# Moving the two sets of transposes of an expert block between the two halves of its gate and up products

## The edit

On TensorE the first half of the gate and up products comes first, then the transposes of the hidden rows, then those of the gathered rows, then the second half and the down products. On ScalarE and VectorE the halves of the hidden rows are taken ahead of those of the gathered rows. Nothing else differs.

```diff
@@ ScalarE, body of a step
                         hi(*now, 0)
+                    hidden_hi(i, u, k)
                     rows_hi(i, u, k)
-                    hidden_hi(i, u, k)
                     if now:
                         hi(*now, 1)
                     result(i, u, k)
@@ VectorE, body of a step
                         lo(*now, 0)
+                    hidden_lo(i, u, k)
                     rows_lo(i, u, k)
-                    hidden_lo(i, u, k)
                     if now:
                         lo(*now, 1)
                     hidden(i, u, k)
@@ TensorE, body of a step
                     slot = last_slot[0] = slot_of(i, u, 1, k)
+                    gate_up(i, u, k, slot, 0)
+                    turn_hidden(i, u, k)
                     turn_rows(i, u, k)
-                    turn_hidden(i, u, k)
-                    gate_up(i, u, k, slot, 0)
                     gate_up(i, u, k, slot, 1)
                     down(i, u, k, before)
```

## What the kernel has to compute

```python
def step(acc, blk):
    tok, w, e = blk
    xb = h_pad[tok]
    hid = jax.nn.silu(xb @ w_gate[e]) * (xb @ w_up[e])
    return acc.at[tok].add((hid @ w_down[e]) * w[:, None]), None
...
shared = (jax.nn.silu(h @ ws_gate) * (h @ ws_up)) @ ws_down
return shared + routed[:t]
```

## Where the time went without the edit

| | |
|---|---|
| median of 3 runs | 1759.24 us (1757.55 to 1760.77) |
| the profiled execution: its time, its span | 1755.08 us, 1753.1 us |
| TensorE matmul busy (PE) | 1572.6 us, 90% |
| TensorE weight load busy (PEld) | 1257.2 us, 72% |
| VectorE busy (DVE) | 979.2 us, 56% |
| ScalarE busy (ACT) | 801.7 us, 46% |
| GpSimd busy (POOL) | 342.1 us, 20% |
| split of one weight piece: ScalarE L1802, VectorE L1873 | 1927 ns, 2287 ns, 156 times each |
| split of half a block's gathered rows: ScalarE L1822, VectorE L1891 | 590 ns, 683 ns, 136 times each |

### One profiled run, no edit

The page is one execution under the profiler, slowest core; times in us unless marked ns, Lnnn a source line. Parts: engine busy times, 40 slices in busy tenths (PEclk is TensorE's granted clock), DMA queues, the critical chain, the costliest instruction groups (busy, mean ns, idle before and its releaser), DMA issues. The chain is left out here.

```text
span 1753.1 us, 29266 instructions
## 1 busy us (share of the span) xinstructions
PE 1572.6 (90%) x7478; PEld 1257.2 (72%) x7479; DVE 979.2 (56%) x1260; ACT 801.7 (46%) x1056; POOL 342.1 (20%) x312
## 2 busy tenths in 40 slices
PE   4898999967998979999996879999999999999946
PEld 2787888833776768888875768887887878888732
DVE  2526832223564552332436766688676688767738
ACT  3415721144454412222212156677676688667701
POOL 1000000000000000000000124455454445444420
PEclk9898999967998989999997989999999999999969
DMA  9212021225124222333421377698798799878557
GB/s 353 80 54 78 11 77 61 83 78 165 58 73 143 77 71 73 96 97 106 170 97 57 134 280 255 228 363 321 266 336 305 264 373 362 289 263 300 201 195 319
DMA packets 114795, 316.13 MB, mean 180 GB/s; under 512 B 34158, under 2 KB 36462, under 8 KB 106024
## 3 DMA queue, kind: packets, MB, share of 16 engines
q1 hardware_dynamic: 94872, 281.01, 45.3%
q0 software_dynamic: 19856, 34.26, 5.4%
HBM read 309.93 MB, written 43.37 MB: 202 GB/s over the span
## 5 line engine op out<-in xcount | busy, mean ns | idle before, releaser
L1873 DVE TENSOR_TENSOR mlo<-wraw,mhi 128x2048 fp32r<-128x2048 f32 x156 | 354.7, 2287 | 105.8 <-ACT mhi L1802 105.6
L1802 ACT ACTIVATE mhi<-wraw 128x2048 fp32r<-128x2048 f32 x156 | 298.5, 1927 | 80.8 <-issue 79.3
L229 DVE TENSOR_TENSOR wlo<-raw,whi 128x2048 fp32r<-128x2048 f32 x51 | 116.5, 2291 | 269.4 <-ACT whi L221 269.2
L221 ACT ACTIVATE whi<-raw 128x2048 fp32r<-128x2048 f32 x51 | 97.2, 1912 | 321.2 <-PE PS L236 298.2
L234 PE MATMUL PS<-mhi,xT_hi 128*128 x544 | 220.2, 405 | 0.0
L236 PE MATMUL PS<-mlo,xT_hi 128*128 x544 | 213.8, 393 | 0.0
L235 PE MATMUL PS<-mhi,xT_lo 128*128 x544 | 212.7, 391 | 0.0
L234 PE MATMUL PS<-hT_hi,whi 128*128 128x512 f32 x416 | 166.0, 399 | 22.1 <-PEq L839 7.7
L235 PE MATMUL PS<-hT_hi,wlo 128*128 128x512 f32 x416 | 165.0, 397 | 0.0
L236 PE MATMUL PS<-hT_lo,whi 128*128 128x512 f32 x416 | 164.4, 395 | 0.0
L1783 POOL DMA_INDIRECT y_dram<-ysb,slotcur x68 | 124.5, 1831 | 139.9 <-ACT ysb L1839 134.0
(11 more groups left out here) (360 smaller groups left out, 2919.7 us busy)
## 6 DMA issues: line engine op xcount, KB each, us to landing
wraw<-in_w_exp_gate_dram SPq DMA_DIRECT2D x104, 512.0 KB, 5.6
wraw<-in_w_exp_up_dram SPq DMA_DIRECT2D x104, 512.0 KB, 7.2
wraw<-in_w_exp_down_dram SPq DMA_DIRECT2D x52, 1024.0 KB, 7.9
raw<-in_w_in_dram SPq DMA_DIRECT2D x36, 1024.0 KB, 5.4
wmr<-in_w_mod_dram SPq DMA_DIRECT2D x32, 512.0 KB, 4.2
yb<-y_dram SPq DMA_DIRECT2D x8, 2048.0 KB, 22.8
wm<-in_w_mod_dram SPq DMA_DIRECT2D x8, 1024.0 KB, 12.2
raw<-in_w_branch_gla_dram SPq DMA_DIRECT2D x4, 1024.0 KB, 4.9
```

What stands on the lines that cost most here:

```text
L221: act.activation(whi[:, i % NSPLIT], raw[:, i % NRAW], ACT.Copy).then_inc(hi_done, 1)
L229: dve.tensor_tensor(wlo[:, i % NSPLIT], raw[:, i % NRAW], whi[:, i % NSPLIT].bitcast(F), ALU.subtract)\
L1802: act.activation(mhi[:, s, :], wraw[:, s], ACT.Copy).then_inc(mhi_done[pc], 1)
L1873: dve.tensor_tensor(mlo[:, s, :], wraw[:, s, :], mhi[:, s, :].bitcast(F), ALU.subtract).then_inc(mlo_done[pc], 1)
```

## Forecast, written ahead of the run

TensorE was taken as all but the bound in the expert stage. Counting 10 us off for the down products' waits and 1 us for filling gave 1759 - 11 = 1748 us, between 1742 and 1757, chance of faster 0.82.

## On the chip

Change in run time: -1.3%.

The changed kernel takes 1735.96 us (median of 4 runs, 1731.65 to 1737.93), the kernel before 1758.82 us (median of 4 runs, 1757.55 to 1760.77). The ratio is 0.9866, 95% interval 0.9844 to 0.9888: faster by 1.3%, or 22.9 us, which is twice the 11 us that were forecast.

A forecast was written before the change was run, and what follows sets the result against it.

The forecast's parts named there:

- what the wait was for: Expert stage, TensorE ahead of the down products: 19 waits, 11.8 us, for VectorE's low half of the transposed hidden rows.
- that the order removes nearly all of it: Ahead of the down products: the low half ends about 1.28 us sooner, more than the longest wait of 1.2 us.
- the size of that term: TensorE's waits ahead of the down products: most of the 11.8 us goes, counted as 10 us.
- the term for filling the pipeline: TensorE's one 8.3 us wait for hidden rows during filling: up to 2.7 us out, counted as 1 us.
- what ScalarE waited for: ScalarE in the expert stage: 56.0 us of waits for weights that land late, without TensorE stopping.
- The feared other side: Blocks with new weights: ScalarE and VectorE wait 2.7 us longer, losing 0.3 us in 52 blocks: 1764 us; slower 0.06.

The follow-up runs named there:

- the repetition: The changed kernel run again with no edit, beside the kernel before on one chip: 1738.48 us, ratio 0.9891 (0.9874 to 0.9907).

## Looking back

### Why the time fell by twice the forecast

**The main cause.** In each step TensorE's down products need the transposed hidden rows split into a high and a low half. In the kernel before, VectorE split the gathered rows of a later block (two low halves, 1.28 us) ahead of the low half of these hidden rows (0.42 us). In 20 of 65 blocks the low half of the hidden rows came late, each time with the gathered rows' just ahead of it on VectorE, and the down products started 0.26 us after its end. With nothing but these two swapped on VectorE, and ScalarE and TensorE as before, the kernel took 1737.1 us against 1758.3 us, the whole gain; the changed kernel took 1738.5 us on the same chip. In 19 of those 20 blocks the down products then started on time, and in one 0.09 us late.

**Why just these 20 blocks.** They are the blocks that come first in a pass of the loop (a pass holds two) and bring new weights. Ahead of the first weight split of such a block ScalarE is idle for 1.34 to 3.65 us. In the stalled block shown below (ScalarE, VectorE):

```profile
1202.48 1.92 ACT L1802 ACTIVATE mhi<-wraw 128x2048 fp32r<-128x2048 f32 x1 [1.88 <-issue]
1204.43 2.29 DVE L1873 TENSOR_TENSOR mlo<-wraw,mhi 128x2048 fp32r<-128x2048 f32 x1 [1.51 <-ACT mhi L1802]
```

"issue" means that the profile shows nothing that the engine waited for. What fills the time is ScalarE's own sequencer, the part that issues its instructions: it turned the loop and read table entries. These two of its four look-ups lie in the idle time (ns of the shortest, median and longest; first and last start in us):

```profile
L1489 ACTq TENSOR_LOAD <-blktab x2: 300/308/317, 1200.8 to 1201.4; - x2
```

Its last record ends at 1202.43, and the split starts 0.05 us later. From there VectorE does its weight split, the gathered rows and the hidden rows one behind the other, and the down products start 6.04 us after ScalarE's split began; in all 20 blocks it is 6.03 to 6.07 us. The other blocks that come first in a pass bring no new weights, and none of them is late. The swap on VectorE takes 1.28 us out of this chain.

**Right: what the wait was for.** The profile put these waits down to the copy of the results on ScalarE. The prediction took them for waits on the hidden rows' low half, from two times in one block (end at 1208.26, start at 1208.52). The swap on VectorE alone removed them.

**Right: that the order removes nearly all of it.** The prediction argued that the low half moves forward by 1.28 us and that the longest wait row was 1.2 us. By the starts of the matmuls the longest wait was 1.34 us, so the margin was not there, but only that one block lay above 1.28 us. With the whole change, 21.1 us of loss in the 65 blocks fell to 1.1 us.

**Wrong, the failed step: the size of that term.** The prediction counted 10 us for these waits, taken from the 11.8 us that the wait rows show as TensorE's idle time from 1050 to 1650 us (12.9 us in all 65 blocks). The waits cost 21.1 us, and 20.0 of them went. A stalled block of the kernel before and an undisturbed one show why (TensorE; last gate and up matmul, first and second down matmul):

```profile
1207.26 0.39 PE L236 MATMUL PS<-mlo,xT_hi 128*128 x1
1208.52 0.49 PE L234 MATMUL PS<-mhi,hT_hi 128*128 x1 [0.87 <-ACT ysb L1839]
1208.85 0.39 PE L235 MATMUL PS<-mhi,hT_lo 128*128 x1
```

```profile
1217.75 0.39 PE L236 MATMUL PS<-mlo,xT_hi 128*128 x1
1217.97 0.39 PE L234 MATMUL PS<-mhi,hT_hi 128*128 x1
1218.20 0.39 PE L235 MATMUL PS<-mhi,hT_lo 128*128 x1
```

A matmul's row is 0.39 us long, but the next starts 0.23 us after it. Idle time counts from the end of the row, so of every wait some 0.16 us is booked as busy. From start to start the first case is 1.26 us and the second 0.22 us: the wait costs 1.04 us and not 0.87. The second matmul then comes 0.33 instead of 0.23 us later, and the following ones are slightly slower too. By starts, the distances ahead of the down products sum to 16 us above the usual one in 20 blocks. About 3.4 us more lie in slower matmuls behind a wait, and 1.5 us in six passes of the loop whose first matmul came late. The same holds with TensorE's order changed alone: 15.4 us in its wait rows, and 37.7 us lost in the 65 blocks (644.2 us, less 65 times 9.33). The Trainium skill says under "Perfetto Trace Analysis", section "Tensor Engine Instruction (MATMUL, LD_WEIGHTS)", that the profiler estimates a matmul's end from its size; the rows of 0.39 us at distances of 0.23 us agree with that.

**Wrong: the term for filling the pipeline.** The prediction read one wait of 8.3 us for the hidden rows as the pipeline's filling and counted 1 us off. The row had no time with it, and the wait lies at the end of the stage, in the first block after the loop, where it ends at 1673.71 us. The changed kernel has it still, 8.4 us, now ahead of that block's first products. The filling took 0.2 us longer instead. What sets this wait is TensorE's sequencer: the loop is written for a fixed largest number of blocks, and the passes that have none are still gone through (the branch that skips each):

```profile
L1471 PEldq COMPARE_BRANCH  x14: 214/214/214, 1661.7 to 1671.4; - x14
```

(In ns the shortest, median and longest, then the first and last start in us.) The 14 empty passes are 0.74 to 0.78 us apart, some 10.5 us together, and the order inside a step has no part in them.

**Wrong, but outside the sum: what ScalarE waited for.** The prediction read 56.0 us of ScalarE ahead of its weight splits as waits for weights that land late. The row says "issue". In all of these waits the split starts within 0.05 us of the last record of ScalarE's own sequencer, so it was not the weights that came last, but the look-ups and branches. Nor did this idle time leave TensorE untouched, as the prediction said of it: it stands at the head of the chain that made the low halves late in the 20 blocks.

**The feared other side.** The prediction's way to a slower time was that ScalarE and VectorE wait some 2.7 us longer for the gathered rows' transposes and lose the throughput that blocks with new weights need. The change on TensorE alone did make the kernel slower, 1773.0 against 1758.3 us, but TensorE was held up by the hidden rows' low half, still in the old order on VectorE, and by late starts into the next pass of the loop, which came from its own sequencer. With VectorE's order changed too, ScalarE's longer waits for the transposes (80.4 us for the hidden rows' from 1050 to 1650 us) cost nothing measurable in the whole time: 1738.5 us against 1737.6 us with TensorE in its old order, and each ratio lies inside the interval of the other. In the traces the 65 blocks take 608.2 and 608.5 us with the whole change, 606.5 and 606.7 us with TensorE in its old order and VectorE's swapped. That is 1.5 to 2 us more, and no gain.

**So what the transposes' new place is worth.** Nothing that these runs can measure once VectorE's order is right, and a loss of 0.8% without it. The title's change is not what made the kernel faster; its companion on VectorE is.

**Left open.** The profiled spans differ by 17.0 us, the medians by 22.9 us; the profiled run of the kernel before (1755.08 us) was below its median and that of the changed one (1737.93 us) above. In the repetition on another set of runs the medians differ by 19.8 us. The 19.4 us found in the blocks fit the latter; the rest is spread between runs and has no cause here. Why matmuls are slower behind a wait is open too.

### What to carry to other kernels

On an engine that works in order, put what the bottleneck needs in this step ahead of what it needs in the next, and try that reordering on the helper engine alone first: here it was the whole gain, and reordering the bottleneck engine itself lost 0.8%. Size a wait of TensorE from the starts of its matmuls in a stalled and in an undisturbed block, not from the idle column; here the idle column held 12.9 of 21.1 us. Before a row of a long window goes into a sum, find the time at which it happened. And where a wait reads "issue", look at the engine's sequencer before blaming a transfer: here ScalarE's waits ahead of its weight splits were its own look-ups and branches.

### What the runs showed of the hardware

- After a wait the matmuls are slower for a while, with all data at hand and the same granted clock of 1.00: the down products' first distance is 0.33 instead of 0.23 us, and their eleven distances sum to 2.62 against 2.49 us.
- A sequencer that is held at a semaphore falls behind its engine, and its loop work then shows. With TensorE's order changed alone, 31 passes of the loop (two blocks each) began 0.47 to 0.79 us after the last down matmul, where 0.23 us is usual. In half of them the down products ahead of it had started without a gap, with the hidden rows' low half ended only some 0.3 us before. In one such pass the down products started at 1181.30 and their issue ended by 1182.15; the turn of the loop, two look-ups of 0.31 us and the addresses and semaphores of the next products took until 1184.61, and the last down matmul had started at 1183.94. In all 31 passes the first product started 0.055 to 0.056 us after the sequencer's last record. In the kernel before six passes began 0.35 to 0.61 us after the last matmul, in all six 0.06 us after the sequencer's last record. In the changed kernel, where the low half is ready 1.1 us or more ahead in every second block, none took over 0.24 us.
- Passes of a loop without work cost the sequencer 0.74 to 0.78 us each, four records a pass (14 passes behind the last blocks of this stage).
- From the end of VectorE's row to the start of the waiting matmul there were 0.26 to 0.27 us in all 20 stalled blocks of the kernel before. Only some 0.04 us of them pass before the sequencer's record for the semaphore begins; the rest is that record, its address work and the start of the matmul. The Trainium skill describes, under "Perfetto Trace Analysis", section "DVE / Act Engine Instruction (TENSOR_ADD, Activation, etc)", that a semaphore update spreads after the end that the profiler reports; the 0.04 us agree with that.
